# Moving one VectorE read of a PSUM bank ahead of five other VectorE operations in the mixer of a two-layer fp32 block

### Which function is being tuned?

```python
h = rms_norm(x, g[2])
proj = h @ w_in[layer]
qa, ka, va, qh, fh, ih, gh = jnp.split(proj, splits, axis=-1)
ya = sliding_window_sink_attention(qa, ka, va, attn_sinks[layer], rel_bias)
ya = rms_norm(ya, attn_out_gain[layer])
yh = hgrn2_mixer(qh, fh, ih, gh, lower_bounds[layer], hgrn_norm_gain[layer], layer == 0)
y = jnp.concatenate([ya, yh], axis=-1) @ w_out[layer]
x = x + rms_norm(y, g[3])
```

### Which lines change?

The take of I, which waits for the last matmul of the I projection, is moved from behind `inputs(0)` and `keys(0)` to ahead of them, once per layer. The calls themselves, the order of all takes and every other engine's program are as they were. `inputs(0)` and `keys(0)` are five VectorE operations (the forget gate, the scaled query, the first level of the tree, the first staged query and key), which wait for ScalarE's sigmoids; two waits for data loaded at the start lie in between.

```diff
@@ -1249,6 +1249,7 @@
                 take(L, C_KV + 3, PROJ[:, F, :], bank[0][:], four=(1, 2)).then_inc(proj_free, 1)
                 take(L, C_KV + 3, PROJ[:, Q, :], bank[1][:]).then_inc(proj_free, 1)
                 take(L, C_GROUP0 + 1, PROJ[:, QA, :], bank[SECOND_BANKS[0]][:]).then_inc(proj_free, 1)
+                take(L, C_GROUP0 + 3, PROJ[:, I, :], bank[SECOND_BANKS[1]][:]).then_inc(proj_free, 1)
                 dve.wait_ge(setup_dma, 80)
                 dve.wait_ge(mask_dma, 16)
 
@@ -1290,7 +1291,6 @@
 
                 inputs(0)
                 keys(0)
-                take(L, C_GROUP0 + 3, PROJ[:, I, :], bank[SECOND_BANKS[1]][:]).then_inc(proj_free, 1)
                 for t in range(NT):
                     it = L * NT + t
                     sink = par[:, L, P_SINK:].rearrange("p (u t) -> p u t", u=2)[:, :, t].unsqueeze(1).to_broadcast([P, 4, 2])
```

### What did one profiled run look like?

One profiled execution on the slowest core, in us unless ns is written; L12 is line 12 of the kernel. 1 busy time (PEld: TensorE's weight loads), 2 busy tenths in 40 slices (PEclk: granted clock), 3 DMA queues, 4 the chain that ended last, 5 costly groups with the idle time before them and its releaser, 6 DMA issues.

```text
span 1941.5 us, 29409 instructions
## 1 busy us (share of the span) xinstructions
PE 1917.6 (99%) x11306; PEld 1581.9 (81%) x11306; DVE 674.2 (35%) x1145; ACT 694.7 (36%) x1035; POOL 809.0 (42%) x367
## 2 busy tenths in 40 slices
PE   9999999999999999999999999999999999999997
PEld 7888888877778888888888888888777788888887
DVE  4222210466666322210162222005666662222103
ACT  5232322454445323232352232224554453232221
POOL 4444354343234444444434343553322344444452
PEclk9999999999999999999999999999999999999999
DMA  6322233222112232332222223232211132322231
GB/s 199 106 89 100 94 111 106 87 99 66 56 66 82 93 107 86 108 105 101 98 88 97 97 92 103 98 110 95 90 67 56 59 105 87 101 93 98 98 113 61
DMA packets 54334, 182.89 MB, mean 94 GB/s; under 512 B 6728, under 2 KB 10344, under 8 KB 54248
## 3 DMA queue, kind: packets, MB, share of 16 engines
q1 hardware_dynamic: 54248, 181.65, 27.9%
HBM read 179.14 MB, written 2.49 MB: 94 GB/s over the span
## 4 chain that ended last, share of the span: by engine, by line
PE 95%; DVE 2%; ACT 0%; issue 0%; DVEq 0%; DMA 0%; SPq 0%; POOLq 0%; POOL 0%; ACTq 0%
PE bank L765 25%; PE bank L767 25%; PE bank L766 25%; PE bank L794 3%; PE bank L786 3%; PE bank L787 2%; PE pair L767 2%; PE pair L766 2%; PE pair L765 2%; PE pair L941 2%; DVE SM L1350 1%; PE pair L814 1%; PE pair L1049 0%; PE pair L980 0%; DMA RAW<-stream 0%
## 5 line engine op out<-in xcount | busy, mean ns | idle before, releaser
L401 POOL TENSOR_TENSOR WLO<-RAW,WHI 128x1024 fp32r<-128x1024 f32 (+1 forms) x334 | 789.0, 2382 | 1100.7 <-ACT WHI L470 937.2
L766 PE MATMUL bank<-HLO,WHI 128*128 128x512 f32 (+1 forms) x1536 | 594.7, 387 | 0.0
L765 PE MATMUL bank<-HHI,WHI 128*128 128x512 f32 x1472 | 582.2, 395 | 0.0
L767 PE MATMUL bank<-HHI,WLO 128*128 128x512 f32 x1472 | 573.4, 390 | 0.0
L470 ACT ACTIVATE WHI<-RAW 128x1024 fp32r<-128x1024 f32 (+1 forms) x334 | 336.0, 1039 | 91.6 <-PE bank L767 55.1
L766 PEld LDWEIGHTS bank<-HLO,WHI 128*128 128x128 f32 x1536 | 288.6, 188 | 56.5 <-issue 0.5
L765 PEld LDWEIGHTS bank<-HHI,WHI 128*128 128x128 f32 x1472 | 276.3, 188 | 59.7 <-issue 0.5
L767 PEld LDWEIGHTS bank<-HHI,WLO 128*128 128x128 f32 x1472 | 276.4, 188 | 58.5
L765 PE MATMUL bank<-UHI,WHI 128*128 128x512 f32 x616 | 242.7, 394 | 0.0
L767 PE MATMUL bank<-UHI,WLO 128*128 128x512 f32 x616 | 241.5, 392 | 0.0
L766 PE MATMUL bank<-ULO,WHI 128*128 128x512 f32 x616 | 239.0, 388 | 0.0
(11 more groups left out here) (218 smaller groups left out, 1923.3 us busy)
## 6 DMA issues: line engine op xcount, KB each, us to landing
RAW<-stream SPq DMA_DIRECT2D x335, 512.0 KB, 3.2
yT<-X SPq DMA_DIRECT2D x16, 128.0 KB, 1.8
X<-xT SPq DMA_DIRECT2D x3, 512.0 KB, 8.1
RAW<-stream SPq DMA_DIRECT2D x2, 256.0 KB, 3.6
X<-xT SPq DMA_DIRECT2D x2, 256.0 KB, 4.5
bias<-rel_scratch SPq DMA_DIRECT2D x4, 128.0 KB
rel_scratch<-SM SPq DMA_DIRECT2D x1, 382.0 KB
mask_sb<-masks SPq DMA_DIRECT2D x1, 256.0 KB, 8.9
```

Of the source, the lines that this page charges most:

```text
L401: pool.tensor_tensor(WLO[:, n, 0:cols], RAW[:, n, 0:cols], WHI[:, n, 0:cols], ALU.subtract)\
L765: pe.matmul(dst, WHI[:, slot, lhs], rhs_hi, start=first, stop=False)
L766: pe.matmul(dst, WHI[:, slot, lhs], rhs_lo, start=False, stop=False)
L767: ins = pe.matmul(dst, WLO[:, slot, lhs], rhs_hi, start=False, stop=last)
```

### What were the times without the change?

| | us |
|---|---|
| time, median of 3 runs (lowest, highest) | 1943.54 (1943.34, 1944.76) |
| the profiled execution: its own time, its span | 1943.34, 1941.5 |
| PE (TensorE matmuls) busy | 1917.6 (99%) |
| DVE (VectorE) busy | 674.2 (35%) |
| ACT (ScalarE) busy | 694.7 (36%) |
| POOL (GpSimd) busy | 809.0 (42%) |
| granted TensorE clock, mean | 0.998 |

### Faster or slower?

Run time went up by 0.65%.

The changed kernel takes 1956.27 us (median of 4 runs, 1956.05 to 1957.16) against 1943.55 us before: 12.7 us longer, ratio 1.0065 with a 95% interval of 1.0047 to 1.0083. The span of the profiled execution grew by the same 12.7 us, from 1941.5 to 1954.2 us. The program of TensorE is the same in both kernels, 11306 matmuls.

The account below looks back on a forecast made before the run. TensorE, busy 99% of the span, was taken to set the time, so only its gaps count. Logits 1.25 us later in each of two layers add 2.5 us to 1943.54, giving 1946.0 us, range 1944.8 to 1947.3 us.

Parts of the forecast that it names:

- which path the change acts on: VectorE's unbroken line from the logits (409.71) to the masked read (421.49) ends TensorE's 1.84 us gap before the probability transposes.
- TensorE's other work up to the transposes keeps its place: Before the probability transposes in each layer: nothing is removed from any engine, and only the gap there grows.
- pass the delay on one for one: From logits to probability transposes: a delay of the logits moves TensorE equally, with no slack seen to give it back.
- the cost of the order by itself: Gate work behind the take of I makes logits start about 1.25 us later per layer, 2.5 us for both.
- The inputs and keys run another 2.6 us, to about 411.0: VectorE's gate work after the take ends at 408.46, filling 1.25 us where it stood idle until the logits at 409.71.
- the forecast gap of 3.1 us: TensorE's gap before the probability transposes, said to grow from 1.84 to about 3.1 us in each layer.
- The strongest way named to a slower time: Later chain pieces (GpSimd weight splits released by logits, or masked-read waits) slip 1 us more per layer: 1948.0 us; slower 0.09.

### Why was the prediction wrong?

The forecast was 1946.0 us, within 0.2% of before; the measured time is 1956.27 us, 0.65% above the kernel before. The main cause: of the five gate operations that now stand behind the take of I (VectorE's read of the recurrence value out of its PSUM bank), three came to run beside the subtractions by which GpSimd makes the low parts of the next weights, and took 5.0 us more per layer. A second cost of 3.4 us came of the lower TensorE clock behind the gap that this opened.

**Right in the main: which path the change acts on.** The forecast said that VectorE's line from the logits over the softmax to the masked read of the first level ends TensorE's gap before the probability transposes, with no slack, so that a later start of the logits moves TensorE. The gap did grow in both layers (from 1.84 to 4.84 us), and nothing behind the transposes gave the shift back: with the clock held up by extra matmuls in the gap, TensorE's waits for masked reads were 4.3 us in eight pieces, as before. Two points of it did not hold. "TensorE's other work up to the transposes keeps its place": the first level's matmuls had to wait until VectorE had read the scores, and a gap of 1.60 us opened there. And the line did not pass the delay on one for one: it held 1.56 us per layer that could be given back, as told below.

**Right: the cost of the order by itself.** It said 2.5 us for both layers, 1.25 us in each. Its own times give slightly more: the take ends at 408.46 us and 2.6 us of gate work end at 411.06 us, 1.35 us after the 409.71 us at which the logits began before; 1.25 us is the idle time that the work fills. With three GpSimd subtractions per layer taken out of both kernels, the changed order took 1943.2 us and the old one 1940.44 us, 2.8 us apart, and in the changed order the logits started 1.33 us later (3.27 us after the take of I instead of 1.94).

**Wrong: "The inputs and keys run another 2.6 us, to about 411.0".** This term carried over the durations that the gate operations had at 404.71 to 407.35 us, where GpSimd stood idle until 407.03 us, to a place inside GpSimd's three subtractions (407.03 to 414.31 us before, 406.71 to 414.44 us after). There they took 7.7 us: 1.31, 2.89 and 2.47 us instead of 0.55, 0.68 and 0.43, and the last two, behind GpSimd's end, 0.68 and 0.48 us as ever. That is the main cause: with the three subtractions replaced by a one-column memset, the same changed order took 1943.2 us instead of 1956.27 us, and all five operations had their old lengths. The logits so started 6.25 us later, not 1.25 us (415.65 against 409.71, and 0.31 us between the traces). Of this VectorE's path got 1.56 us per layer back, because the small softmax operation that had met GpSimd before (1.73 us) no longer did (0.17 us). What was left, about 4.6 us per layer, is TensorE's new gap of 1.60 us and the old one's growth of 3.0 us, 9.2 us in both layers.

The sign stood in the trace before: an operation on 128x8 elements took 1.73 us where its neighbour on as many took 0.17 us, and it ended as GpSimd did (414.34 and 414.31 us). The size for a large operation stood there too: of the eight products of the recurrence's output and its gate, one per layer ran beside a subtraction and took 2.72 us, where their median is 0.69 us (source row and timelines of the kernel before):

```profile
L1284 DVE TENSOR_TENSOR Y<-Y,GATE x8: 692/694/2721, 556.0 to 1525.9; 128x512 f32<-128x512 f32 x8
558.90 2.72 DVE L1284 TENSOR_TENSOR Y<-Y,GATE 128x512 f32<-128x512 f32 x1
558.56 2.52 POOL L401 TENSOR_TENSOR WLO<-RAW,WHI 128x1024 fp32r<-128x1024 f32 x1 [3.26 <-ACT WHI L470]
```

The Trainium skill has the rule, in "SBUF — State Buffer", section "Who interferes with whom": a VectorE instruction with two SBUF inputs contends with a GpSimd instruction that reads SBUF, as does one in a 2-port mode (tensor_scalar can enter those), and "Whoever issues first gets the shared pair for the whole instruction". The traces agree: the take of I (one input in PSUM) ran beside the subtractions in 0.69 us, as ever, and so did the logits (PSUM and bias) before the change, in 1.29 us for two, and the reduction, which has one input, in 1.22 us; in this stretch only operations of the other two kinds were stretched. That GpSimd's subtractions were the cause is shown by taking them out; that the kind of the operation decides which ones are caught is the pattern of these rows, and no run changed the inputs of one operation alone.

**Missed: the clock.** The forecast took all work behind the gap at its old speed. TensorE stood still for 4.84 us, its granted clock fell from 1.00 to 0.50, and the transposes and what followed ran at 1.2 GHz: from the start of the transposes to that of the next small matmuls (L1012) it took 425.94 to 431.92, 5.98 us, instead of 421.59 to 425.51, 3.92 us, and 6.69 us instead of 3.91 in layer 1. With 16 extra matmuls in each gap the clock stayed at 1.00, the stretch took 3.92 us, and the kernel 1952.88 us: the clock's part is 3.4 us. The two slow stretches are 2.06 and 2.78 us longer, 4.8 us together. About 1.0 us of it did not count, since at the lower clock TensorE came to the next masked read when that was already done: its waits for masked reads were 3.3 us in six pieces instead of 4.3 us in eight. The remaining difference of 0.4 us is not explained. In the kernel before, the gap was 1.84 us and the clock stayed up; what it would have done behind the forecast gap of 3.1 us, no run shows. The Trainium skill, in "TensorE: Matmul & The Clock Gate", section "HAM oscillation — how this bites in real kernels", tells of the same course, waits after which matmuls start cold (at the lower clock), and the trace agrees: both gaps of over 4.8 us were followed by transposes of 1.94 us instead of 1.06 us.

**The account.** 1956.27 - 1943.67 (the kernel before beside the experiments) = 12.6 us: 3.4 us by the clock, and 1952.88 - 1943.67 = 9.2 us by gaps (two times 1.60 and 3.0 us), in which the order alone has 2.5 to 2.8 us and the rest, 6.4 to 6.7 us, is the stretching, less what the small softmax operation gave back (2 x (5.0 - 1.56) = 6.9 us by the rows of layer 0).

**The strongest way named to a slower time** was a further slip of about 1 us per layer in later pieces of the chain, weight splits on GpSimd released by the logits among them. GpSimd was in the matter, but not by lateness: its subtractions began when they had before (406.71 us, 407.03 in the kernel before, with 0.31 us between the traces), and stood in VectorE's way.

### What carries over to other kernels?

A duration belongs to the stretch in which it was measured. Before an operation of VectorE with two SBUF inputs (or a tensor_scalar in SBUF) is moved, look at what GpSimd does at the new place: here each one caught there stood until the running subtraction ended, by up to 2.2 us, and 2.6 us of work became 7.7 us. Look also for operations in the trace that are far too long for their size, as they show where this is already paid; and if a gap of TensorE will grow to several microseconds, add the slow matmuls behind it to the sum.

### What did the runs show of the hardware?

- VectorE and GpSimd took turns: when one stretched operation ended, the next one waited again (2.89 and 2.47 us in a row), since GpSimd's next subtraction had come in between. GpSimd lost little by it: its second and third subtraction took 2.58 and 2.85 us where the first took 2.38 us, and the three 7.73 us instead of 7.28 us. The short VectorE operations beside the long GpSimd ones so advanced by one operation per subtraction.
- A small size did not protect: an operation on 128x8 elements took 1.73 us beside a subtraction and 0.17 us without it.
- TensorE's clock: after a gap of 1.84 us the granted clock stayed at 1.00, after gaps of 4.84 and 4.85 us it was at 0.50, and with 3.79 us of matmuls without use in the gap it stayed at 1.00, which made the kernel 3.4 us faster.
